# Split-precision attention scores: three 64-row matmuls replaced by one 64-row and one stacked 128-row matmul

## The edit

For each head, q and k get two operands of 128 rows: `first` or `second` for head 0 or 1, with the high part of q over the low part of q in the other half of the rows, and the low part of k over the high part of k (rows swapped for head 1). One matmul over 128 rows then gives both mixed products; high by high stays a matmul over 64 rows. To fill these operands, ScalarE writes q's high part in two instructions on 64 partitions each instead of one on 128, and k's high part in three instructions (two of 64 partitions and one of 128) instead of one; VectorE writes each low part in two instructions instead of one. The exponentials are written over the scores (`s_sb = p_sb`), which frees the room, and VectorE's first instruction of a step waits for the transposes of the step before last instead of its exponential.

```diff
-        s_sb, p_sb = (s0, s1), (p0, p1)
+        k_hi, v_hi, v_lo = (k_hi0, k_hi1), (vA_hi, vB_hi), (vA_lo, vB_lo)
+        q_heads, k_heads = ((q_first0, q_second0), (q_first1, q_second1)), ((k_first0, k_second0), (k_first1, k_second1))
+        low_rows, top_rows = slice(0, 64), slice(64, P)
+        head_rows, other_rows = (low_rows, top_rows), (top_rows, low_rows)
+        s_sb = p_sb = (s0, s1)
...
-                        ins = product(e, ps[:, bank + h, 0:width], q_hi[x][r, qs], q_lo[x][r, qs], k_hi[x][r, ks], k_lo[x][r, ks], True, not ends_here)
+                        e.matmul(ps[:, bank + h, 0:width], q_heads[x][hd][r, qs], k_hi[x][r, ks], start=True, stop=False)
+                        ins = e.matmul(ps[:, bank + h, 0:width], q_heads[x][hd][:, qs], k_heads[x][hd][:, ks], start=False, stop=not ends_here)
...
+            def q_high(x, t, source):
+                e.activation(q_heads[x][0][low_rows, t], source[low_rows], ACT.Copy, scale=0.125)
+                e.activation(q_heads[x][1][top_rows, t], source[top_rows], ACT.Copy, scale=0.125).then_inc(qkv_hi, 1)
+
+            def k_high(x, t, source):
+                e.activation(k_heads[x][0][top_rows, t], source[low_rows], ACT.Copy)
+                e.activation(k_heads[x][1][low_rows, t], source[top_rows], ACT.Copy)
+                e.activation(k_hi[x][:, t], source, ACT.Copy).then_inc(qkv_hi, 1)
...
-                            e.activation(k_hi[x][:, halves[h]], ps[:, 7, :], ACT.Copy).then_inc(qkv_hi, 1)
+                            k_high(x, halves[h], ps[:, 7, :])
...
+            def q_low(x, t, source):
+                for hd in range(2):
+                    mine, other = head_rows[hd], other_rows[hd]
+                    ins = e.scalar_tensor_tensor(q_heads[x][hd][other, t], source[mine], 0.125, f32(q_heads[x][hd][mine, t]), ALU.mult, ALU.subtract)
+                ins.then_inc(low_done, 1)
+
+            def k_low(x, t, source):
+                for hd in range(2):
+                    mine = head_rows[hd]
+                    ins = e.tensor_tensor(k_heads[x][hd][mine, t], source[mine], f32(k_hi[x][mine, t]), ALU.subtract)
+                ins.then_inc(low_done, 1)
...
-                            e.tensor_tensor(k_lo[x][:, halves[h]], ps[:, 7, :], f32(k_hi[x][:, halves[h]]), ALU.subtract).then_inc(low_done, 1)
+                            k_low(x, halves[h], ps[:, 7, :])
...
                     if g >= 2:
-                        e.wait_ge(exped, g - 1)
+                        e.wait_ge(pt_done, g - 1)
```

More of the change, by code:

```diff
@@ L978, in fox @@
         groups = (3, 2, 1, 0)
-        vA_hi, vA_lo, vB_hi, vB_lo, v_t, k_hiB, k_loB, q_hiB, q_loB, negc_b, s0, s1, p0, p1, pt_hi, pt_lo, sum0, sum1, stat, waited = carve(
+        vA_hi, vA_lo, vB_hi, vB_lo, v_t, k_second0, k_hi1, k_first1, k_second1, negc_b, s0, s1, q_first1, q_second1, pt_hi, pt_lo, sum0, sum1, stat, waited = carve(
             ("vA_hi", [P, KT, P], F32R), ("vA_lo", [P, KT, P], F32R), ("vB_hi", [P, KT, P], F32R), ("vB_lo", [P, KT, P], F32R), ("v_t", [P, S], F32),
-            ("k_hiB", [P, S], F32R), ("k_loB", [P, S], F32R), ("q_hiB", [P, S], F32R), ("q_loB", [P, S], F32R), ("negc_b", [P, 2, S], F32),
-            ("s0", [P, S], F32), ("s1", [P, S], F32), ("p0", [P, S], F32), ("p1", [P, S], F32),
+            ("k_second0", [P, S], F32R), ("k_hi1", [P, S], F32R), ("k_first1", [P, S], F32R), ("k_second1", [P, S], F32R), ("negc_b", [P, 2, S], F32),
+            ("s0", [P, S], F32), ("s1", [P, S], F32), ("q_first1", [P, S], F32R), ("q_second1", [P, S], F32R),
             ("pt_hi", [P, KT, 256], F32R), ("pt_lo", [P, KT, 256], F32R), ("pool_sum0", [P, PAD + S], F32), ("pool_sum1", [P, PAD + S], F32),
             ("fox_stat", [P, 16], F32), ("fox_waited", [P, 2 * KT], F32))
-        k_hiA, k_loA, q_hiA, q_loA = (nc.alloc_sbuf_tensor_at(f"{n}A", [P, S], F32R, offset=y_at + (4 + i) * S * 4)
-                                      for i, n in enumerate(("k_hi", "k_lo", "q_hi", "q_lo")))
-        q_hi, q_lo, k_hi, k_lo, v_hi, v_lo = (q_hiA, q_hiB), (q_loA, q_loB), (k_hiA, k_hiB), (k_loA, k_loB), (vA_hi, vB_hi), (vA_lo, vB_lo)
-        s_sb, p_sb = (s0, s1), (p0, p1)
+        k_hi0, k_first0, q_first0, q_second0 = (nc.alloc_sbuf_tensor_at(f"{n}0", [P, S], F32R, offset=y_at + (4 + i) * S * 4)
+                                                for i, n in enumerate(("k_hi", "k_first", "q_first", "q_second")))
+        k_hi, v_hi, v_lo = (k_hi0, k_hi1), (vA_hi, vB_hi), (vA_lo, vB_lo)
[3 more added lines that the diff above has]
+        s_sb = p_sb = (s0, s1)
         f_abs, f_min, negc_rows, ones_rows = (nc.alloc_sbuf_tensor_at(n, [8, S], F32, offset=tmp_at + (11 + i) * S * 4)
@@ L1238, in act @@
             e.wait_ge(*done("q0"))
-            e.activation(q_hi[0][:, :], pair(1), ACT.Copy, scale=0.125).then_inc(qkv_hi, 1)
+            q_high(0, slice(0, S), pair(1))
             e.wait_ge(*done("k0"))
-            e.activation(k_hi[0][:, :], pair(2), ACT.Copy).then_inc(qkv_hi, 1)
+            k_high(0, slice(0, S), pair(2))
             e.wait_ge(*done("v0"))
@@ L1257, in filled @@
                             e.wait_ge(*(done(f"q{p}") if h else (half_done, 3 * p - 2)))
-                            e.activation(q_hi[x][:, halves[h]], ps[:, 7, :], ACT.Copy, scale=0.125).then_inc(qkv_hi, 1)
+                            q_high(x, halves[h], ps[:, 7, :])
                         if ends[j][f"k{h}"] == (g, early):
                             e.wait_ge(*(done(f"k{p}") if h else (half_done, 3 * p - 1)))
-                            e.activation(k_hi[x][:, halves[h]], ps[:, 7, :], ACT.Copy).then_inc(qkv_hi, 1)
+                            k_high(x, halves[h], ps[:, 7, :])
                         if ends[j][f"v{h}"] == (g, early):
@@ L1331, in dve @@
             e.wait_ge(qkv_hi, 1)
-            e.scalar_tensor_tensor(q_lo[0][:, :], pair(1), 0.125, f32(q_hi[0][:, :]), ALU.mult, ALU.subtract).then_inc(low_done, 1)
+            q_low(0, slice(0, S), pair(1))
             e.wait_ge(qkv_hi, 2)
-            e.tensor_tensor(k_lo[0][:, :], pair(2), f32(k_hi[0][:, :]), ALU.subtract).then_inc(low_done, 1)
+            k_low(0, slice(0, S), pair(2))
             e.wait_ge(qkv_hi, 3)
@@ L1349, in filled @@
                             e.wait_ge(qkv_hi, 6 * p - 3 + h + 1)
-                            e.scalar_tensor_tensor(q_lo[x][:, halves[h]], ps[:, 7, :], 0.125, f32(q_hi[x][:, halves[h]]), ALU.mult, ALU.subtract).then_inc(low_done, 1)
+                            q_low(x, halves[h], ps[:, 7, :])
                         if ends[j][f"k{h}"] == (g, early):
                             e.wait_ge(qkv_hi, 6 * p - 3 + h + 3)
-                            e.tensor_tensor(k_lo[x][:, halves[h]], ps[:, 7, :], f32(k_hi[x][:, halves[h]]), ALU.subtract).then_inc(low_done, 1)
+                            k_low(x, halves[h], ps[:, 7, :])
                         if ends[j][f"turn{h}"] == (g, early):
```

## What the kernel has to compute

```python
def forgetting_attention(q, k, v, log_f):
    c = jnp.cumsum(log_f, axis=1).transpose(0, 2, 1)
    ...
        s = jnp.einsum('bhqd,bshd->bhqs', qb, k, preferred_element_type=jnp.float32)
        s = s * scale + cb[..., None] - c[:, :, None, :]
        ...
        s = jnp.where(mask, s, -jnp.inf)
        p = jax.nn.softmax(s, axis=-1)
        return jnp.einsum('bhqs,bshd->bqhd', p.astype(v.dtype), v)
```

## The kernel as it stood

| what | before |
|---|---|
| median of three runs | 3378.52 us |
| profiled execution: its own time, and its span | 3374.66 us, 3372.9 us |
| TensorE busy in the whole span | 3254.7 us (96%) |
| stretch 150 to 200 us: TensorE, VectorE, ScalarE busy; granted clock | 46.84, 26.36, 20.25 us; 1.00 |
| stretch 100 to 150 us: TensorE, VectorE, ScalarE busy; granted clock | 48.41, 24.66, 18.00 us; 0.97 |
| TensorE's waits from 78 to 425 us, for VectorE's low part of k | 4.3 us, 6 times |
| the same, for the low part of q | 1.6 us, 3 times |
| the same, for ScalarE's copies of u, and of v before its transposes | 5.5 us, 5 times; 4.3 us, 3 times |

### Its profile

One profiled execution on the slowest core, in us unless ns is written; L12 is line 12 of the kernel. 1 busy time (PEld: TensorE's weight loads), 2 busy tenths in 40 slices (PEclk: granted clock), 3 DMA queues, 4 the chain that ended last, 5 costly groups with the idle time before them and its releaser, 6 DMA issues.

```text
span 3372.9 us, 40329 instructions
## 1 busy us (share of the span) xinstructions
PE 3254.7 (96%) x15123; PEld 2648.8 (79%) x15123; DVE 1839.5 (55%) x2102; ACT 817.2 (24%) x1182; POOL 2011.7 (60%) x1363
## 2 busy tenths in 40 slices
PE   7999889999999999998999999999999999999998
PEld 5777678788888888877778888887887787877787
DVE  5444434744444458776844443467567666575641
ACT  4333334001000143244111110131112323223211
POOL 4111666988888855545878888876744231413265
PEclk9999999999999999999999999999999999999999
DMA  5110032111211141124111121143224110201143
GB/s 176 34 32 29 19 120 93 44 56 50 62 50 44 56 144 44 51 62 137 38 44 56 50 62 50 44 150 88 79 59 147 38 52 20 72 19 53 38 140 104
DMA packets 242214, 228.02 MB, mean 68 GB/s; under 512 B 8829, under 2 KB 204069, under 8 KB 242105
## 3 DMA queue, kind: packets, MB, share of 16 engines
q1 hardware_dynamic: 221504, 183.46, 18.0%
q10 hardware_dynamic: 20600, 43.07, 3.7%
HBM read 188.65 MB, written 33.64 MB: 66 GB/s over the span
## 4 chain that ended last, share of the span: by engine, by line
PE 77%; DVE 8%; POOL 7%; ACT 3%; issue 3%; ACTq 1%; DMA 1%; SPq 0%; DVEq 0%; POOLq 0%
PE ps L385 24%; PE ps L387 24%; PE ps L386 24%; POOL Y L793 1%; PE ps L675 1%; POOL w_lo L1765 1%; PE ps L2983 1%; POOL w_hi L1764 1%; POOL w_lo L375 1%; PE ps L1189 1%; ACTq L2551 1%; DVE Y L839 1%; ACTq L2579 1%; POOL w_hi L373 1%; DVE ml_st_lo L3225 1%
## 5 line engine op out<-in xcount | busy, mean ns | idle before, releaser
L385 PE MATMUL ps<-H_hi,w_hi 128*128 128x512 f32 x2080 | 833.7, 401 | 38.0 <-DVE ffn_sum_gate L1644 5.9
L373 POOL TENSOR_TENSOR w_hi<-raw,one_col 128x1024 fp32r<-128x1024 f32 (+1 forms) x151 | 306.0, 2026 | 939.1 <-PE ps L387 917.3
L387 PE MATMUL ps<-H_hi,w_lo 128*128 128x512 f32 x2080 | 813.5, 391 | 0.0
L386 PE MATMUL ps<-H_lo,w_hi 128*128 128x512 f32 x2080 | 812.5, 391 | 0.0
L385 PEld LDWEIGHTS ps<-H_hi,w_hi 128*128 128x128 f32 x2080 | 392.7, 189 | 126.4 <-issue 11.3
L1765 POOL TENSOR_TENSOR w_lo<-raw,w_hi 128x512 fp32r<-128x512 f32 x360 | 468.7, 1302 | 28.2
L1764 POOL TENSOR_TENSOR w_hi<-raw,one_col 128x512 fp32r<-128x512 f32 x360 | 380.9, 1058 | 152.5 <-PE ps L387 138.1
L387 PEld LDWEIGHTS ps<-H_hi,w_lo 128*128 128x128 f32 x2080 | 391.9, 188 | 83.6
L386 PEld LDWEIGHTS ps<-H_lo,w_hi 128*128 128x128 f32 x2080 | 392.7, 189 | 76.7 <-issue 1.9
L375 POOL TENSOR_TENSOR w_lo<-raw,w_hi 128x1024 fp32r<-128x1024 f32 (+1 forms) x151 | 393.0, 2603 | 11.8
L1675 DVE TENSOR_TENSOR Y<-Y,ps 128x1024 f32<-128x1024 f32 x144 | 175.8, 1221 | 186.6 <-PE ps L387 186.5
(11 more groups left out here) (542 smaller groups left out, 5913.8 us busy)
## 6 DMA issues: line engine op xcount, KB each, us to landing
raw<-in_w_in SPq DMA_DIRECT2D x49, 512.0 KB
raw<-in_ffn_w_gate SPq DMA_DIRECT2D x44, 512.0 KB
raw<-in_ffn_w_up SPq DMA_DIRECT2D x44, 512.0 KB
raw<-in_ffn_w_down SPq DMA_DIRECT2D x44, 512.0 KB
x_dram<-Y SPq DMA_DIRECT2D x32, 512.0 KB, 5.1
b_X<-x_dram SPq DMA_DIRECT2D x24, 512.0 KB, 5.4
raw<-in_ev_w_in SPq DMA_DIRECT2D x17, 512.0 KB
raw<-in_od_w_in SPq DMA_DIRECT2D x16, 512.0 KB
```

Source lines behind the costliest of these rows:

```text
L373: pool.tensor_tensor(w_hi[s][:, :n], raw[s][:, :n], one_col[:, :].broadcast_to([P, n]), ALU.mult).then_inc(split_hi, 1)
L385: pe.matmul(o, l_hi, r_hi, start=first, stop=False, skip_group_check=onto)
L386: pe.matmul(o, l_hi, r_lo, start=False, stop=False, skip_group_check=onto)
L387: return pe.matmul(o, l_lo, r_hi, start=False, stop=last, skip_group_check=onto)
```

## Expected

TensorE was taken to bound the attention stage, busy 46 to 48 us of each 50. From 3378.5 us, minus 4 for scores, plus 15 for conversions and 3 for slower matmuls after waits, gave 3392.5 us; range 3377 to 3408.

## Measured

The edit cost 0.82% of the run time.

The kernel after took 3406.92 us (median of four runs, 3403.92 to 3408.56) beside 3377.78 us of the kernel before on the same chip: a ratio of 1.0082, 95% interval 1.007 to 1.0094. The change costs about 29 us.

What follows compares the result with a forecast made beforehand.

Steps and rivals of the forecast that it cites:

- Conversions: Attention stage, q and k halves: longer ScalarE and VectorE conversions make 19 us, of which 15 us are taken as lost.
- conversions hidden behind other queued work: Attention stage: where q and k conversions hide, less is lost, so 15 us were taken instead of 19 us.
- Score matmuls: Attention scores on TensorE: 16.6 us of columns removed, less 12.8 us for 64 more switches, a gain of about 4 us.
- The price of a switch: Attention scores on TensorE: each switch between 64-row and 128-row operands costs about 0.2 us.
- steps with one column half keep two switches: Attention scores: these steps get no further switches; the 32 steps with two halves get two more each, 64 in all.
- Clock: TensorE in the attention stage: longer waits can slow the matmuls that follow, for which 3 us were added.
- exponentials over the scores change nothing: Attention softmax: exponentials in place change no order on TensorE, since the transposes waited for stand ahead of the scores anyway.

## Review

### Why the prediction was right about the side and half the size

The main cause of the loss is shown: with only the longer conversions of q and k put into the kernel before, it took 3409.34 us beside 3376.81 us, as much as the whole change costs (3406.92 beside 3377.78), and TensorE's waits for those conversions were 25.2 us instead of 5.9. The rest of the loss is put down to the granted clock, which fell more often.

The prediction forecast a slower kernel, 3392 us, in a range of 3377 to 3408 that holds the measured time near its end: 29 us were lost where it had 14. The range caught the time, 1 us from its end, and the sum did not: its three terms missed by 4, 5 and some 6 us, all to the same side.

- Conversions. It held that TensorE starts the next half chunk (512 tokens of the next pair's projections, made between the scores) only when the low part of the last one is written, that a copy on 64 partitions is as long as on 128 (in the kernel after, 0.59 and 0.60 us), and that this makes 1.9 us for each half of k and 1.3 us for each of q, 19 us in all. That was right: the waits grew by 19.2 us. The step that failed was to take off 4 us for conversions hidden behind other queued work. None were: the three halves of q without a recorded wait before are waited for as well after. With as many extra instructions of that size put behind the signal instead of ahead of it, the kernel took 3376.19 us beside 3378.2 us, so the lateness costs and the work does not.
- Score matmuls. It credited 4 us to TensorE: 16.6 us of columns removed, less 64 further switches between 64 and 128 rows at 0.2 us. The trace has no gain: the scores take 65.8 us after and 65.0 before. The price of a switch was right. The step that failed was that steps with one column half keep two switches and so gain the whole product. They keep two, but the second one moved: before, it stood in front of the small matmul of the causal mask, and added 0.1 us to the gap there; after, it stands between two full matmuls, and their gap is 0.43 us. So a step of 512 columns went from 0.34 + 0.24 + 0.31 us (the one that starts at 92.41 us before) to 0.43 + 0.34 us (at 93.61 us after) and fell by 0.12 us, not 0.23; steps with two halves rose by 0.04 to 0.15 us. With the two matmuls alone, and conversions as before, the kernel took 3374.72 us beside 3376.81 us; with both of them over 128 rows, 3351.39 us. So the switches took back what the third product gave.
- Clock. It gave 3 us to slower matmuls after longer waits. The granted clock of the stage fell from 0.97 to 0.95: TensorE worked at half clock for 39.0 us of it instead of 17.1, which is worth some 11 us by estimate, and 9 us are left when waits and scores are taken from the 29.0 us by which the stage grew. The mechanism was right and the size too small: while q, k and v are made the clock falls in eight stretches instead of three. No run changed the clock alone, so this share rests on the trace's account and not on an experiment.

That exponentials over the scores change nothing was right: alone they gave 3377.57 us beside 3376.81 us, a ratio of 1.0002 (0.9992 to 1.0011).

The Trainium skill, "TensorEngine Tiling (Array Packing)", Key Properties, says that changing the tiling mode drains TensorE. The traces fit that, though they do not show the drain itself: 0.42 to 0.43 us between alternating score matmuls of 64 and 128 rows, 0.23 us between those of the same row count.

The Trainium skill, "TensorE: Matmul & The Clock Gate", Part 3, The mechanism, says that a weight load overlaps a running matmul only where the row groups differ. The trace of the kernel after disagrees (PEld is the weight load):

```profile
228.56 0.19 PEld L1171 LDWEIGHTS ps<-k_second,q_second 128*128 128x128 f32 x1 [0.19 <-issue]
...
232.15 0.19 PEld L385 LDWEIGHTS ps<-H_hi,w_hi 128*128 128x128 f32 x1
...
232.38 0.40 PE L385 MATMUL ps<-H_hi,w_hi 128*128 128x512 f32 x1
```

At full clock a 128-row load of 0.19 us starts 0.23 us ahead of its matmul, under another matmul on the same 128 rows. After a 64-row matmul the load starts only together with its own matmul, at 228.56. The measurement decides: the same row groups do not keep a load from being covered, and a change of the row count does. The same section also lets a load that goes to a background weight buffer be pulled ahead, which would fit the covered loads; no run here shows that buffer.

### What to carry to other kernels

Count a removed matmul together with the row counts of its neighbours: alternating 64-row and 128-row matmuls of 512 columns come every 0.43 us, so two of them (0.86 us) are no shorter than three of one kind (0.69 us). Where a transfer buffer is handed back by a signal, every instruction ahead of the signal is paid in full by whoever waits for it, and an instruction on 64 of 128 partitions saved nothing here (0.59 and 0.60 us). Copies that only a later consumer needs belong behind the signal, but then they must not read the buffer that is handed back. The copies of this change do read it; the run with the work behind the signal copied from SBUF into scratch, and no run filled the score operands that way. A wait on the bounding engine can cost more than its length, since the clock may fall after it.

### What the runs showed of the hardware

A switch between 64 and 128 contracted rows adds 0.2 us, about half of it to the gap at the switch and half to the next gap: 0.33 and 0.34 us where the scores follow the filler in the kernel before, 0.42 to 0.43 us in each gap where the row counts alternate, and 0.23 us without a switch, all for 512 columns. In this stage, switches make up 30.5 us of 66.1 us of score time, which the run with two matmuls over 128 rows shows by leaving 35.6.

The clock can fall during a wait of TensorE or soon behind it. In the kernel after, all six waits for k, of 2.5 to 2.7 us, came with a fall. In four of them the clock was already at half at the end of the wait, as here, where the first matmul takes 0.80 us instead of 0.50:

```profile
212.48 0.80 PE L385 MATMUL ps<-H_hi,w_hi 128*128 128x512 f32 x1 [2.70 <-DVE k_second L1348]
213.08 0.63 PE L386 MATMUL ps<-H_lo,w_hi 128*128 128x512 f32 x1
```

In the other two it fell 1.3 us after the end of the wait. Of the six waits for q, of 1.3 to 1.9 us, two were followed by a fall, 1.1 and 1.4 us later. With the conversions alone it was five of the six waits for k, and again two of the six for q. Before, of the six waits for k, of 0.5 to 0.9 us, one was; the other two falls among the fillers of that kernel came 2.0 and 1.5 us after waits of 1.44 us for ScalarE's copy of v.
